# Filler products between the modulation slabs at the start of a decoder trunk

## What was changed

Filler products are put between the slabs: the first two slabs have two fillers behind each, the third and fourth slab too, each of the last four has two ahead of it, and four stand behind the last turned rows. The three fillers behind the parameter turns become two. The fillers behind the turning of x write another PSUM bank (4), and TensorE waits ahead of them for seven of the eight copies of x. The order of the loads stays.

```diff
-            def warm(count):
+            def warm(count, bank=5):
 
                 for _ in range(count):
-                    mm(ps[5][:, :], ar[:, 1536:1536 + P], ar[:, 1024:1536], start=True, stop=True)
+                    mm(ps[bank][:, :], ar[:, 1536:1536 + P], ar[:, 1024:1536], start=True, stop=True)
...
-            project(2)
+            for _ in range(2):
+                project(1)
+                warm(WARM[2])
             pe.wait_ge(s_row, 16 * PARAM_LOADS)
...
             last.then_inc(s_parT, 1)
             warm(WARM[2])
...
-            project(2)
-            warm(WARM[3])
+            pe.wait_ge(s_xT, KC - 1)
+            for _ in range(2):
+                project(1)
+                warm(WARM[3], 4)
...
             mean_square(0)
-            project(FIRST - 4)
+            for _ in range(FIRST - 4):
+                warm(WARM[3], 4)
+                project(1)
             turn_rows()
+            warm(2 * WARM[3], 4)
...
-WARM = (6, 1, 3, 0)
+WARM = (6, 1, 2, 2)
```

## The program it belongs to

```python
def layer(l, x, c, h0, conv0, S0, pos0):
    mod = jax.nn.silu(c.astype(F32)) @ mod_w[l].astype(F32) + mod_b[l].astype(F32)
    sh1, sc1, gt1, sh2, sc2, gt2 = jnp.split(mod[:, None, :], 6, axis=-1)
    h = (rmsnorm(x, norm1_g[l]) * (1.0 + sc1) + sh1).astype(dt)
    u = h @ w_in[l]
    ...   # RG-LRU and HGRN2 heads from u, then w_out, the residual, and the
    ...   # feed-forward part: dense in layer 0, 8 experts with 2 chosen in layer 1
```

## Baseline

| | us |
|---|---|
| time, median of 3 runs (lowest, highest) | 1430.52 (1428.0, 1432.66) |
| span of the profiled execution | 1428.5 |
| TensorE busy in it | 1382.5 (97%) |
| VectorE busy | 1038.6 (73%) |
| ScalarE busy | 829.0 (58%) |
| DMA, mean over the span | 297 GB/s |

### One profiled run, no edit

One profiled execution on the slowest core, in us unless ns is written; L12 is line 12 of the kernel. 1 busy time (PEld: TensorE's weight loads), 2 busy tenths in 40 slices (PEclk: granted clock), 3 DMA queues, 4 the chain that ended last, 5 costly groups with the idle time before them and its releaser, 6 DMA issues.

```text
span 1428.5 us, 20701 instructions
## 1 busy us (share of the span) xinstructions
PE 1382.5 (97%) x7907; PEld 1164.7 (82%) x7907; DVE 1038.6 (73%) x1236; ACT 829.0 (58%) x864; POOL 60.0 (4%) x72
## 2 busy tenths in 40 slices
PE   8999999999999998989999999999999999999986
PEld 4788878999988887777888888888888888888765
DVE  3488355554444883468988888888898888888997
ACT  3235454444423345245777777777777777777765
POOL 1000000000000000012010000000000001000111
PEclk8899999999999999999999999999999999999998
DMA  9976697866559831648979999999999999999990
GB/s 299 338 245 218 212 301 233 280 211 219 186 183 325 278 105 38 207 165 320 351 272 395 391 379 393 355 393 388 359 397 372 369 394 357 395 388 373 399 354 31
DMA packets 264008, 423.72 MB, mean 297 GB/s; under 512 B 10353, under 2 KB 152377, under 8 KB 263938
## 3 DMA queue, kind: packets, MB, share of 16 engines
q1 hardware_dynamic: 243712, 397.22, 78.6%
q10 hardware_dynamic: 17810, 17.03, 3.5%
q0 software_dynamic: 2416, 8.52, 1.6%
HBM read 408.93 MB, written 13.88 MB: 296 GB/s over the span
## 4 chain that ended last, share of the span: by engine, by line
PE 87%; DVE 7%; ACT 3%; issue 2%; DMA 1%; POOL 0%; ACTq 0%; DVEq 0%
PE ps L936 20%; PE ps L938 20%; PE ps L937 20%; PE ps L800 7%; PE ps L920 4%; PE ps L684 2%; PE ps L752 2%; PE ps L1093 1%; DMA y_rows_back<-y_rows_hbm,lot_indices 1%; DVE uT L1725 1%; PE ps L779 1%; PE ps L638 1%; DVE slab_lo L1993 1%; PE ps L985 1%; PE ps L671 1%
## 5 line engine op out<-in xcount | busy, mean ns | idle before, releaser
L1993 DVE TENSOR_TENSOR slab_lo<-ring,slab_hi 128x2048 fp32r<-128x2048 f32 x264 | 604.2, 2294 | 80.4 <-ACT slab_hi L1497 78.4
L1497 ACT CAST slab_hi<-ring 128x2048 fp32r<-128x2048 f32 x261 | 497.8, 1908 | 137.0 <-PE ps L938 136.6
L936 PE MATMUL ps<-slab_hi,tokens_hi 128*128 128x512 f32 (+1 forms) x768 | 291.7, 380 | 8.8 <-DVE slab_lo L1993 7.0
L938 PE MATMUL ps<-slab_hi,tokens_lo 128*128 128x512 f32 (+1 forms) x768 | 287.9, 375 | 0.0
L937 PE MATMUL ps<-slab_lo,tokens_hi 128*128 128x512 f32 (+1 forms) x768 | 286.6, 373 | 0.0
L936 PEld LDWEIGHTS ps<-slab_hi,tokens_hi 128*128 128x128 f32 x768 | 144.9, 189 | 35.5 <-DVE slab_lo L1993 9.5
L938 PEld LDWEIGHTS ps<-slab_hi,tokens_lo 128*128 128x128 f32 x768 | 144.8, 189 | 26.7
L937 PEld LDWEIGHTS ps<-slab_lo,tokens_hi 128*128 128x128 f32 x768 | 144.9, 189 | 25.3
L800 PE MATMUL ps<-hT,ring 128*128 128x264 f32 x704 | 160.9, 387 | 0.0
L800 PEld LDWEIGHTS ps<-hT,ring 128*128 128x128 f32 x704 | 132.6, 191 | 22.1 <-issue 0.8
L936 PE MATMUL ps<-slab_hi,act_hi 128*128 128x512 f32 x352 | 140.6, 399 | 2.5 <-DVE slab_lo L1993 2.5
(11 more groups left out here) (415 smaller groups left out, 1760.2 us busy)
## 6 DMA issues: line engine op xcount, KB each, us to landing
ring<-in_moe_w SPq DMA_DIRECT2D x264, 1024.0 KB, 13.6
ring<-in_mod_w SPq DMA_DIRECT2D x48, 1024.0 KB, 9.0
ring<-in_ffn_w SPq DMA_DIRECT2D x30, 1024.0 KB, 6.3
ring<-in_w_in SPq DMA_DIRECT2D x24, 1024.0 KB, 10.2
ring<-in_w_out SPq DMA_DIRECT2D x8, 1024.0 KB, 5.2
out_new_S_sample<-S ACTq DMA_DIRECT2D x8, 512.0 KB, 9.4
y_rows_hbm<-y_rows ACTq DMA_DIRECT2D x7, 512.0 KB, 6.7
y_rows_hbm<-zero_rows ACTq DMA_DIRECT2D x1, 3072.0 KB, 16.6
```

The costliest lines, as they stand in the source:

```text
L936: mm(out, x, w, start=start, stop=False)
L938: return mm(out, xl, w, start=False, stop=stop)
L1497: cp(wH[t % 3][:, :], w).then_inc(s_hi, 1)
L1993: tt(wL[t % 3][:, :], w, wH[t % 3][:, :].bitcast(fp32), ALU.subtract).then_inc(s_lo, 1)
```

## Measured

About level: a run takes 0.40% more time than it did.

The changed kernel takes 1435.46 us (median of 13 runs, 1432.11 to 1437.07); the kernel before, timed beside it, 1428.10 us (13 runs, 1422.62 to 1432.79). The ratio is 1.0040, with a 95% interval from 1.0025 to 1.0054: slower by 5.7 us, between 3.6 and 7.7 us (the ratio and its bounds times 1428.1). The span of the profiled execution went from 1428.5 to 1435.0 us.

A forecast was written before the change was run, and what follows sets the result against it. TensorE alone was taken to bound the first 48 us; -1.0 (x earlier) - 8.6 (clock) + 13.7 (fillers) - 1.4 (idle filled) gives 2.7 us later, about 3 with waits: 1433.6 us, between 1430.0 and 1440.0.

The forecast's parts named there:

- That TensorE bounds this stretch and passes its delay on: First 48 us: TensorE alone orders the work, so what it gains or loses by then goes to the end.
- That the fillers hold the clock, and that this is worth 8.6 us: From about 30.3 to 47.5 us: 17 us nearly all busy at 1.2 GHz, some 8.6 us at 2.4 GHz.
- The price of a filler: Behind the turning of x: about 0.85 us each at full clock, 13.7 us for 16, of which 1.4 us fill idle time.
- That x is turned 1.0 us earlier: Ahead of the turning of x: fillers fill idle time and stay at full clock, gaining about 1.0 us.
- the predicted 2.7 us for the start: Up to the first w_in products: -1.0 - 8.6 + 13.7 - 1.4 gives 2.7 us later.
- the 0.3 us added for waits: At the start: small waits for the copied rows, taking the sum from 2.7 to about 3 us.
- the range: Whole kernel: a time between 1430.0 and 1440.0 us.
- within 0.3%: Whole kernel: time within 0.3% of the kernel before, chance 0.56.
- slower: Whole kernel: slower than the kernel before by more than 0.3%, chance 0.36.

## Review

### Why the prediction was right or wrong

**The main cause.** The kernel became slower (5.7 us, 0.40%) because sixteen new filler products stand on TensorE's own path between the turning of x and the first w_in products. They take 14.7 us there, and give back only 8.7 us of clock and 1.4 us of idle time; the fillers further ahead win another 0.7 us. The w_in products end 3.97 us later (62.91 against 58.94 us), and nothing behind them takes that back. The sixteen products in one block behind the slabs, where the slabs keep the low clock, made the kernel 0.90% slower in place of 0.40%; half of them at the same places made it 0.12% faster (interval 0.24% faster to equal), and with none behind the turning of x it took the time of before (0.9997). So they do hold the clock, but there are more of them than that needs. The 4.0 us of the start are shown; the rest of the measured 5.7 us, whose interval is 3.6 to 7.7 us, is not traced to a cause.

**That TensorE bounds this stretch and passes its delay on: right.** No row of the stretch in the changed kernel has idle time before it, the distance of 3.97 us is still 3.97 us at 177 us, and taking the last four fillers out alone (3.52 us) lowered the time by 3.0 us by the ratios. At one and the same mean granted clock, 0.991, the changed kernel's runs took 1432.1 to 1432.3 us and those without the last four 1429.0 to 1429.4 us.

**That the fillers hold the clock, and that this is worth 8.6 us: right.** The granted clock had been 0.50 from about 30.3 to 47.4 us in the kernel before; with the fillers every window from 23 to 63 us has 1.00. Slabs, turned rows and sums of squares took 16.2 us of busy time before (24.39 to 41.94 us less 1.36 us of idle time) and 10.3 us after (23.69 to 48.67 us less 14.7 us of fillers), the w_in products 17.0 and 14.2 us: 5.9 and 2.8 us, together 8.7 us. The Trainium skill, TensorE: Matmul & The Clock Gate, Part 1, says that "the default state is throttled, and activity releases the throttle"; the trace agrees, with the clock at 1.00 through the slabs once fillers stand between them. That TensorE was busy did not release it by itself: from 30.3 to 41.9 us it was 100% busy in the kernel before, and the clock stayed at 0.50.

**The price of a filler: the step that was mis-sized.** The prediction took 0.85 us each, 13.7 us for sixteen, which is the time of a filler inside a block: two more in a block lengthen its row by 1.72 us (3.68 against 1.96 us). Start to start the trace has 1.89 to 1.90 us for each of the four pairs between turned rows and a slab, 1.80 and 1.81 us for the two next to the sums of squares, and 3.52 us for four: 14.7 us. Each of the seven blocks of fillers thus took 0.1 to 0.2 us more than that (1.7 us for a pair, 3.4 us for four), which is 1.0 us of the sum. What costs this at the ends of a block is not shown.

**That x is turned 1.0 us earlier: mis-sized.** It was 0.7 us (23.69 against 24.39 us). The same price accounts for it: the six fillers ahead of the turning of x took 1.91, 1.80 and 1.72 us a pair from start to start, 5.4 us where 0.85 us each makes 5.1. With the two corrections the predicted 2.7 us for the start become 4.0 us, the 3.97 us of the trace; the 0.3 us added for waits weren't there.

**What the sum had no term for.** The profiled execution of the changed kernel ends 6.5 us after that of the kernel before, 2.6 us more than its start explains. They lie in two places where the clock was low in both kernels and came back later in the changed one: four slabs took 6.17 in place of 4.68 us, the router's products 6.61 in place of 5.47 us. The timed difference, 5.7 us, has an interval of 3.6 to 7.7 us that holds the 4.0 us of the start with or without this. A second trace of each kernel repeated it, but with the moments at which the clock changes repeated as well. In all four traces in which fillers held the clock at the start, those slabs took 5.35 us or more and the router's products 6.60 us or more, and in all four in which it was low there, 4.68 and 5.55 us or less; yet between the first w_in products and the end, compared with the kernel before, the trace of the kernel without the last four fillers gained 1.2 us, and that of the kernel with one filler in place of two lost 2.6 us. Over the timed runs an estimate from the granted clocks gives 28 us of low clock behind the start in the kernel before and 33 us in the changed one, each to 2 or 3 us. So holding the clock at the start may bring more low clock later; it stays open.

**The chances.** The time lay in the range, and the direction was as forecast. But "within 0.3%" was called likelier than "slower", since 3 us lies under that bound of 4.3 us, and the measured 0.4% lies above it. The 1.3 us of mis-sized terms don't decide this: the start they make up, 4.0 us, is 0.28%. Only the uncounted part does, and the interval, 0.25% to 0.54%, leaves both open. That the predicted 1433.6 us lies within 2 us of the measured 1435.46 us is in part luck: it was 3.1 us above a time before of 1430.52 us, and the kernel before, timed beside the changed one, took 1428.10 us.

### What to carry to other kernels

A filler on the path of the engine that bounds the kernel is bought at full price: add up its time from start to start of a neighbouring row, not its array time, and compare it with the busy time at half clock that it can save. Begin with the fewest that hold the clock; here one per slab held it as well as two, and that turned 4.0 us lost at the start into 2.5 us gained (whether still fewer would hold it was not tried). And where runs of one kernel spread over 10 us, read the cost of a local change from the stretch in which it acts, and take the total from many runs, not from two spans.

### What the runs showed of the hardware

TensorE was busy without a gap from 30.3 to 41.9 us in the kernel before, with slabs that use 32 columns of weights and turns of 9 columns, and the clock stayed at 1.2 GHz; it came back at 47.4 us, after the w_in products had begun at 41.94 us. A window of it (the second number is TensorE's busy time):

```profile
32.00:34.00 2.00, 2.00 (x18) 1.28 (x20) 1.63 (x11) 0.25 (x1) 0.00 (x0) 0.50 1.10 349
```

So a TensorE that the profile calls fully busy can stay at half clock. With a single filler of 512 columns beside each slab it stayed at 2.4 GHz from 24 us on. Whether the fillers keep the clock up by being there, or by filling the 0.89 and 0.47 us of idle time that came shortly before the fall at 30.3 us, no run separates; where all sixteen stood in one block behind the slabs, the idle time was back, the clock fell at 29.0 us and returned at 46.1 us, 5.7 us into the block.

The time at low clock is not the same in every execution of one kernel: the mean granted clock was 0.985 to 0.987 in the fastest four of 29 runs of the kernel before (under 1425 us) and 0.979 to 0.980 in the slowest four (above 1432 us). Where the later falls lie also differs between kernels in parts of the program that are alike: the same four slabs took 4.68, 6.17 and 5.35 us in the kernel before, the changed one and the one without the last four fillers. The Trainium skill, TensorE: Matmul & The Clock Gate, Part 1, calls the number of slow products "run-variable", depending on where the throttle's own cycle stands when a kernel starts; that single executions of these kernels lie up to 10.2 us apart (1422.62 to 1432.79 us before) fits that, though no run here shows that this is the reason.
